# Expert loop of a two-block transformer: the down product of a block moved behind the up product of the next

## The chip, the cores and the metric

The program runs on one core of one Trainium2 chip. The metric is device time in microseconds (us) of one execution; lower is better. TensorE (PE) multiplies matrices and transposes, VectorE (DVE) and ScalarE (ACT) do elementwise work, GpSimd (POOL) issues the indirect transfers, and the queue of SyncE (SP) issues the weight transfers.

## The reference

Two transformer blocks run one after the other on 512 tokens of width 1024. The stage that matters is the mixture of experts at the end of the second block: 64 experts, 8 for each token, each expert two 1024x256 matrices (gate, up) and one 256x1024 matrix (down), in float32.

```python
def expert_block(args):
    toks, ws, e = args
    xb = u_pad[toks]
    hid = jax.nn.silu(xb @ we_gate[e]) * (xb @ we_up[e])
    return (hid @ we_down[e]) * ws[:, None]
```

Each result row is added to the row of its token. A shared expert, a residual and a norm follow.

## The kernel before, in words

Everything ahead of the expert loop is unchanged and takes the first 1900 us. The rest is a loop over 48 blocks of 128 rows. A block has two halves of 64 rows, and each half belongs to one expert. Even blocks use buffers with p = 0, odd blocks those with p = 1. The sorted list of halves is cut into four quarters; quarter 0 and 1 give the two halves of the even blocks, quarter 2 and 3 those of the odd blocks. So there are four places for weights ("lanes"), each with its own gate, up and down matrix (1 MB each), and lane c of a block is used again two blocks later. If the expert of that lane is then the same, nothing is loaded. If it is another, a "run" begins, and three transfers of 1024 KB bring the new weights. The inputs give 47 runs: four for blocks 0 and 1, two each for eight blocks (counted from 0: blocks 14, 17, 26, 29, 30, 34, 35 and 37), one each for 27 blocks, and none for eleven.

The parts of a block, with the names used from here on:

- T(b), `block_transposes` (L1238): eight 128x128 transposes of the gathered rows into two PSUM banks. It waits for the gather. ScalarE's `block_rows` (L1752) copies the banks to SBUF and counts `xT_done`.
- UP(b), `block_up` (L1259): gate and up product, 32 matmuls in pairs. It waits for the gate and up weights of the block and adds to `up_through`.
- Then ScalarE's `block_gate` (L1757, silu) and VectorE's `block_hidden` (L2333, product).
- HT(b), `hidden_transposes` (L1266): two transposes into bank 4, which VectorE's `block_hidden_T` (L2338) copies out and counts `hT_done`.
- DOWN(b), `block_down` (L1280): 16 matmuls in two halves. It waits for `hT_done` and for the down weights, and its second half adds to `down_through`. VectorE's `block_out` (L2345) scales the two banks.
- GpSimd scatters the result of block b to the rows of the output with an add (L676), copies a column of routing weights (L681) and gathers the rows of block b+2 (L663, L666), one after the other in its own order.

What sets the order around the change is written out by hand: each engine has its own list of these parts, and semaphores tie the lists together. SyncE's list is the one below. A run may be loaded when the block that used its lane last is through: gate and up wait for UP(b-2) (`up_through`), down waits for DOWN(b-2) (`down_through`). The three transfers of a run, and the runs, are issued strictly one after the other:

```python
for name, through, k, dst in (("we_gate", "up_through", KD, ...),
                              ("we_up", "up_through", KD, ...),
                              ("we_down", "down_through", 2, ...)):
    if not first:
        sp.wait_ge(S(f"{name}_in"), m * 16)
    sp.wait_ge(S(through), free)
    sp.nop(nofuse=True)
    sp.dma_start(...)
```

The change does not touch this list, nor GpSimd's.

Of the kernel before, what the change touches and what calls it, by code (L numbers as in the profile page):

```python
# [70 lines left out]
def two_blocks(nc, A, out_T, u_rows, y_rows):  # L71
# [7 lines left out]
    with ctx:  # L79
# [5 lines left out]
        def S(name):  # L85

            if name not in sems:
                sems[name] = ctx.enter_context(nc.semaphore(name))
            return sems[name]
# [625 lines left out]
        def _(pe):  # L715
# [516 lines left out]
            def block_transposes(b, p, gathers):  # L1232

                pe.wait_ge(S(f"x_gathered{p}"), gathers * 16)
                for half in range(2):
                    for q in range(4):
                        c = (4 * half + q) * P
                        ins = nc.tensor.transpose(banks[half][:, q * P:(q + 1) * P], moe["X"][:, p, c:c + P], ident)  # L1238
                    ins.then_inc(S("moe_tr"), 1)
# [10 lines left out]
            def block_up(b, p):  # L1250
                needed = loads_needed(b)
                pe.wait_ge(S("xT_done"), b * 2 + 2)
                for name in ("we_gate", "we_up"):
                    pe.wait_ge(S(f"{name}_in"), needed)
                out = banks[2 + p].rearrange("p (t n) -> p t n", n=FE)
                for k in range(KD):
                    for c in range(2):
                        gate_up = moe["gu"][:, 2 * p + c, :].rearrange("p (t k n) -> p t k n", t=2, n=FE)
                        ins = nc.tensor.matmul(rows_of(out, c), columns_of(moe["xT"][:, p, :], k, c), gate_up[:, :, k, :],  # L1259
                                               start=k == 0, stop=k == KD - 1)  # L1260
                ins.then_inc(S("up_through"), 1)

            def hidden_transposes(b, p):
                pe.wait_ge(S("moe_hid"), b + 1)
                for f in range(2):
                    ins = nc.tensor.transpose(banks[4][:, f * P:(f + 1) * P],  # L1266
                                              moe["hid"][:, p, :].rearrange("p (r f) -> p f r", f=2)[:, f, :], ident)
                ins.then_inc(S("moe_ht"), 1)

            def block_down(b, p):  # L1270
                needed = loads_needed(b)
                pe.wait_ge(S("hT_done"), b + 1)
                pe.wait_ge(S("we_down_in"), needed)
                for half in range(2):

                    pe.wait_ge(S("y_copied"), b * 2 + (2 * TT + half - 1))
                    for k in range(2):
                        for c in range(2):
                            at = k * D + 512 * half
                            ins = nc.tensor.matmul(rows_of(banks[5 + half], c), columns_of(moe["hidT"][:, p, :], k, c),  # L1280
                                                   moe["dn"][:, 2 * p + c, at:at + 512], start=k == 0, stop=k == 1)
                    ins.then_inc(S(("moe_y", "down_through")[half]), 1)
# [3 lines left out]
                                            max_val=MAX_BLOCKS // 2 - 1)  # L1286
            pairs = pairs_but_one + 1
            block_transposes(0, 0, 1)
            block_up(0, 0)
            block_transposes(1, 1, 1)  # L1290
            hidden_transposes(0, 0)
            block_down(0, 0)
            with pe.Fori(1, pairs) as i:


                for b, p in ((i * 2 + (-1), 1), (i * 2, 0)):
                    block_up(b, p)
                    block_transposes(b + 1, 1 - p, i + 1)
                    hidden_transposes(b, p)
                    block_down(b, p)  # L1300
            block_up(pairs_but_one * 2 + 1, 1)
            hidden_transposes(pairs_but_one * 2 + 1, 1)
            block_down(pairs_but_one * 2 + 1, 1)

# [12 lines left out]
        def _(act):  # L1317
# [167 lines left out]
            for p in range(FT):  # L1485
                for part in range(2):
                    i = 2 * p + part
# [261 lines left out]
            def block_rows(b, p):  # L1749
                for half in range(2):  # L1750
                    act.wait_ge(S("moe_tr"), b * 2 + (half + 1))
                    nc.scalar.activation(moe["xT"][:, p, 512 * half:512 * half + 512], banks[half][:, :], ACT.Copy)\  # L1752
                      .then_inc(S("xT_done"), 1)

            def block_gate(b, p):
                act.wait_ge(S("up_through"), b + 3)
                nc.scalar.activation(moe["sg"][:, p, :], banks[2 + p][:, 0:FE], ACT.Silu).then_inc(S("moe_sg"), 1)  # L1757
# [3 lines left out]
                                            max_val=MAX_BLOCKS // 2 - 1)  # L1761
            pairs = pairs_but_one + 1
            block_rows(0, 0)
            block_gate(0, 0)
            block_rows(1, 1)
            with act.Fori(1, pairs) as i:
                for b, p in ((i * 2 + (-1), 1), (i * 2, 0)):
                    block_gate(b, p)
                    block_rows(b + 1, 1 - p)
            block_gate(pairs_but_one * 2 + 1, 1)  # L1770
            squares("n6", lambda k: (S("h_done"), 4 * KD + k + 1))

# [2 lines left out]
        def _(dve):  # L1775
# [158 lines left out]
            for i in range(2 * FT):  # L1934
                p, part = divmod(i, 2)
# [139 lines left out]
            for g in range(SG):  # L2075
                s = g % 2
                for c in range(TT):
                    n = TT * g + c
                    b = n % 2
# [251 lines left out]
            def block_hidden(b, p):  # L2331
                dve.wait_ge(S("moe_sg"), b + 1)
                nc.vector.tensor_tensor(moe["hid"][:, p, :], moe["sg"][:, p, :], banks[2 + p][:, FE:2 * FE], ALU.mult)\  # L2333
                  .then_inc(S("moe_hid"), 1)

            def block_hidden_T(b, p):
                dve.wait_ge(S("moe_ht"), b + 1)
                nc.vector.tensor_copy(moe["hidT"][:, p, :], banks[4][:, 0:2 * P]).then_inc(S("hT_done"), 1)  # L2338

            def block_out(b, p, added):  # L2340
                dve.wait_ge(S("w_known"), b + 1)
                dve.wait_ge(S(f"y_added{p}"), added * 16)
                for half in range(2):
                    dve.wait_ge(S(("moe_y", "down_through")[half]), b + (1 + 2 * half))
                    nc.vector.tensor_scalar(moe["y"][:, p, 512 * half:512 * half + 512], banks[5 + half][:, :],  # L2345
                                            moe["wcol"][:, p:p + 1], None, ALU.mult).then_inc(S("y_copied"), 1)
# [6 lines left out]
                                            max_val=MAX_BLOCKS // 2 - 1)  # L2353
            pairs = pairs_but_one + 1
            block_hidden(0, 0)
            block_hidden_T(0, 0)
            block_out(0, 0, 1)
            with dve.Fori(1, pairs) as i:
                for b, p, added in ((i * 2 + (-1), 1, i), (i * 2, 0, i + 1)):
                    block_hidden(b, p)  # L2360
                    block_hidden_T(b, p)
                    block_out(b, p, added)
            block_hidden(pairs_but_one * 2 + 1, 1)
            block_hidden_T(pairs_but_one * 2 + 1, 1)
            block_out(pairs_but_one * 2 + 1, 1, pairs)
            for tt in range(TT):
# [99 lines left out]
```

## Time and profile before

| | |
|---|---|
| median of 3 runs | 2594.37 us (2594.13 to 2597.54) |
| profiled execution, its own time | 2594.37 us |
| its span | 2592.1 us |
| PE busy | 2343.6 us (90%) |
| expert loop on PE | from 1900.96 us (first T) to 2540.50 us (last DOWN starts) |

All times are us from the start of the span. In the timeline a row gives start, duration, engine, line, operation and, in brackets, how long the engine had been idle before and who ended it. The table by stretches gives for each stretch its length and the busy time of each engine, then the granted clock of TensorE (1.00 is 2.4 GHz), the busy share of the DMA engines and what they moved. The SP rows are the moments at which a weight transfer was issued; when it landed is seen only where an engine waited for it.

### The profile page before, as it was taken

How to read it: one execution, taken by the hardware profiler on the slowest of the kernel's cores; microseconds unless marked ns; L12 is line 12 of the kernel's file. 1: busy time of each engine (PE TensorE's matmuls, PEld its weight loads, DVE VectorE, ACT ScalarE, POOL GpSimd, SP SyncE). 2: the span in 40 equal slices, each digit the busy share in tenths (PEclk: the TensorE clock that was granted, in tenths of full speed). 3: DMA queues.
4: the chain of work that ended last, by engine and by line, in shares of the span. 5: the costliest groups of instructions: out<-in, count | busy, mean ns of one | idle time of the engine just before them, and what ended most of it. 6: DMA issues, size and time to landing. Idle time of an engine off the chain costs nothing.

```text
span 2592.1 us, 27700 instructions
## 1 busy us (share of the span) xinstructions
PE 2343.6 (90%) x10152; PEld 1474.2 (57%) x10153; DVE 1168.5 (45%) x1731; ACT 697.8 (27%) x1077; POOL 664.6 (26%) x417
## 2 busy tenths in 40 slices
PE   5999996899998988999999698999979989988994
PEld 3886343688877855687777575467433333333332
DVE  4545424369986044678888633012721111111113
ACT  3333335233333133333433232112311111100111
POOL 2331001234434322233333122022112222222220
PEclk8998668899998988999999799999999999999997
DMA  3323000135454212222222122121398788999853
GB/s 125 88 68 130 0 1 1 65 98 195 165 192 154 73 41 67 85 78 65 72 75 66 33 65 98 65 97 53 130 349 281 223 311 289 340 328 349 262 164 114
DMA packets 160650, 353.67 MB, mean 136 GB/s; under 512 B 9456, under 2 KB 96496, under 8 KB 142384
## 3 DMA queue, kind: packets, MB, share of 16 engines
q1 hardware_dynamic: 143280, 297.18, 32.3%
q0 software_dynamic: 16128, 51.06, 8.3%
q10 hardware_dynamic: 1152, 4.19, 0.4%
q8 instruction: 61, 1.00, 0.2%
q14 instruction: 29, 0.24, 0.0%
HBM read 326.19 MB, written 34.60 MB: 139 GB/s over the span
## 4 chain that ended last, share of the span: by engine, by line
PE 77%; DMA 9%; DVE 9%; ACT 2%; issue 2%; SPq 0%; POOL 0%; POOLq 0%; DVEq 0%; ACTq 0%
PE bank L728 26%; PE bank L1259 10%; PE bank L1002 7%; PE bank L719 7%; PE bank L1280 6%; DMA arena<-in_we_down 4%; PE bank L918 3%; PE bank L831 2%; PE bank L854 2%; PE bank L773 2%; DMA arena<-in_we_up 2%; PE bank L1238 1%; DVE hn L1797 1%; PE bank L737 1%; PE bank L1041 1%
## 5 line engine op out<-in xcount | busy, mean ns | idle before, releaser
L1259 PE MATMUL bank<-arena,hn 128*64 128x512 f32 x1536 | 348.7, 607 | 26.4 <-DMA arena<-in_we_up 25.7
L635 POOL TENSOR_TENSOR w_low_flat<-arena,in_high 128x1024 fp32r<-128x1024 f32 (+1 forms) x73 | 185.2, 2559 | 393.5 <-ACT in_high L1541 393.4
L1259 PEld LDWEIGHTS bank<-arena,hn 128*64 128x64 f32 x1536 | 117.8, 140 | 250.0 <-issue 248.9
L1280 PE MATMUL bank<-arena 128*64 128x512 f32 x768 | 175.4, 598 | 28.5 <-DVE arena L2338 26.1
L2333 DVE TENSOR_TENSOR inv<-inv,bank 128x256 f32<-128x256 f32 x48 | 20.2, 421 | 367.0 <-ACT inv L1757 367.0
L1757 ACT ACTIVATE inv<-bank 128x256 f32<-128x256 f32 x48 | 18.5, 385 | 556.6 <-PE bank L1259 556.6
L719 PE MATMUL bank<-arena 128*128 128x512 f32 x320 | 143.0, 606 | 6.5 <-DMA arena<-in_w_br_ssd 6.5
L619 POOL TENSOR_TENSOR w_low<-arena,w_high 128x2048 fp32r<-128x2048 f32 x22 | 102.7, 4669 | 169.3 <-ACT w_high L1460 169.3
L2345 DVE TENSOR_SCALAR sq<-bank,arena 128x512 f32<-128x512 f32 x96 | 72.1, 751 | 147.8 <-PE bank L1280 147.8
L1002 PE MATMUL bank<-in_x,in_high 128*128 128x512 f32 x336 | 135.5, 403 | 0.0
L728 PE MATMUL bank<-x_high,w_high 128*128 128x512 f32 x336 | 133.5, 397 | 0.6 <-POOL w_low L619 0.6
L1002 PE MATMUL bank<-in_x,w_low_flat 128*128 128x512 f32 x336 | 132.3, 394 | 0.0
L728 PE MATMUL bank<-x_high,w_low 128*128 128x512 f32 x336 | 132.3, 394 | 0.0
L728 PE MATMUL bank<-x_low,w_high 128*128 128x512 f32 x336 | 132.3, 394 | 0.0
L1002 PE MATMUL bank<-x_low,in_high 128*128 128x512 f32 x336 | 132.1, 393 | 0.0
L676 POOL DMA_INDIRECT y_halves<-sq,rows_out x48 | 76.4, 1591 | 204.6 <-DVE sq L2345 204.6
L1280 PEld LDWEIGHTS bank<-arena 128*64 128x64 f32 x768 | 52.4, 136 | 118.4 <-issue 117.7
L719 PEld LDWEIGHTS bank<-arena 128*128 128x128 f32 x320 | 62.2, 195 | 82.1 <-issue 81.4
L1928 DVE SCALAR_TENSOR_TENSOR arena<-arena,small 128x512 f32<-128x512 f32 x84 | 101.6, 1210 | 3.0
L598 POOL TENSOR_TENSOR w_low<-arena,z_w_high 128x2048 fp32r<-128x2048 f32 (+2 forms) x15 | 64.9, 4327 | 140.2 <-ACT z_w_high L1351 140.2
L728 PE MATMUL bank<-in_x,in_high 128*128 128x512 f32 x232 | 95.2, 410 | 3.1 <-DVE arena L2135 1.7
L2060 DVE SCALAR_TENSOR_TENSOR arena<-bank,cols,arena 128x511 f32<-128x511 f32 (+2 forms) x96 | 71.9, 749 | 49.7 <-ACT arena L1615 47.4
(421 smaller groups left out, 4870.6 us busy)
## 6 DMA issues: line engine op xcount, KB each, us to landing
arena<-in_we_gate SPq DMA_DIRECT2D x47, 1024.0 KB
arena<-in_we_up SPq DMA_DIRECT2D x47, 1024.0 KB
arena<-in_we_down SPq DMA_DIRECT2D x47, 1024.0 KB, 7.6
arena<-in_w_in SPq DMA_DIRECT2D x40, 1024.0 KB, 5.4
arena<-in_w_ada SPq DMA_DIRECT2D x12, 2048.0 KB, 8.1
arena<-in_w_up SPq DMA_DIRECT2D x22, 1024.0 KB, 10.9
arena<-in_w_in SPq DMA_DIRECT2D x18, 512.0 KB, 4.7
arena<-in_w_out SPq DMA_DIRECT2D x4, 2048.0 KB, 7.9
```

The costliest lines, as they stand in the source:

```text
L619: pool_eng.tensor_tensor(up_low(pair), w, up_high(pair).bitcast(f32), ALU.subtract)\
L635: pool_eng.tensor_tensor(in2_tile(j, "low"), in2_tile(j, "whole"), in2_tile(j, "high").bitcast(f32), ALU.subtract).then_inc(S("w_low"), 1)
L676: pool_eng.indirect_dma_start(y_rows, bass.IndirectOffsetOnAxis(rows_out[p][:, :], 0), moe["y"][:, p, :], None, compute_op=ALU.add).then_i ...
L719: ins = nc.tensor.matmul(out, w(k), rhs(k), start=first and k == 0, stop=last and k == nk - 1)
L728: ins = nc.tensor.matmul(out, w, x, start=k == 0 and n == 0, stop=k == KD - 1 and n == 2)
L918: ins = nc.tensor.matmul(banks[t % 7][:, :], w, x, start=k == 0 and n == 0, stop=k == FT - 1 and n == 2)
L1002: ins = nc.tensor.matmul(banks[i % 2][:, :], w[:, k, :], x, start=k == 0 and n == 0, stop=k == KD - 1 and n == 2)
L1259: ins = nc.tensor.matmul(rows_of(out, c), columns_of(moe["xT"][:, p, :], k, c), gate_up[:, :, k, :], start=k == 0, stop=k == KD - 1)
L1280: ins = nc.tensor.matmul(rows_of(banks[5 + half], c), columns_of(moe["hidT"][:, p, :], k, c), moe["dn"][:, 2 * p + c, at:at + 512], start= ...
L1928: ins = nc.vector.scalar_tensor_tensor(out, w[:, k, :], C_ACT[:, k:k + 1], out, ALU.mult, ALU.add)
L2060: nc.vector.scalar_tensor_tensor(buf[:, back:T], banks[i % 2][:, 0:T - back], col("conv_w2", (3 - back) * 32 + ch), buf[:, back:T], ALU.mu ...
L2345: nc.vector.tensor_scalar(moe["y"][:, p, 512 * half:512 * half + 512], banks[5 + half][:, :], moe["wcol"][:, p:p + 1], None, ALU.mult).the ...
```

## The change

On PE a block's order was UP(b), T(b+1), HT(b), DOWN(b). Now it is HT(b-1), T(b+1), UP(b), DOWN(b-1): the down product of a block comes after the up product of the next one. A wait on `xT_done` is added ahead of T(b+1), because T(b+1) writes the banks that ScalarE must have emptied of block b. ScalarE copies the rows of block b+1 ahead of the silu of block b, and VectorE copies the transposed hidden rows of b-1, multiplies those of b, and scales the output of b-1.

```diff
             block_transposes(0, 0, 1)
+            pe.wait_ge(S("xT_done"), 2)
+            block_transposes(1, 1, 1)
             block_up(0, 0)
-            block_transposes(1, 1, 1)
-            hidden_transposes(0, 0)
-            block_down(0, 0)
             with pe.Fori(1, pairs) as i:
                 for b, p in ((i * 2 + (-1), 1), (i * 2, 0)):
+                    hidden_transposes(b + (-1), 1 - p)
+                    pe.wait_ge(S("xT_done"), b * 2 + 2)
+                    block_transposes(b + 1, 1 - p, i + 1)
                     block_up(b, p)
-                    block_transposes(b + 1, 1 - p, i + 1)
-                    hidden_transposes(b, p)
-                    block_down(b, p)
+                    block_down(b + (-1), 1 - p)
+            hidden_transposes(pairs_but_one * 2, 0)
             block_up(pairs_but_one * 2 + 1, 1)
+            block_down(pairs_but_one * 2, 0)
             hidden_transposes(pairs_but_one * 2 + 1, 1)
             block_down(pairs_but_one * 2 + 1, 1)
...
             block_rows(0, 0)
+            block_rows(1, 1)
             block_gate(0, 0)
-            block_rows(1, 1)
             with act.Fori(1, pairs) as i:
                 for b, p in ((i * 2 + (-1), 1), (i * 2, 0)):
+                    block_rows(b + 1, 1 - p)
                     block_gate(b, p)
-                    block_rows(b + 1, 1 - p)
...
             block_hidden(0, 0)
-            block_hidden_T(0, 0)
-            block_out(0, 0, 1)
             with dve.Fori(1, pairs) as i:
-                for b, p, added in ((i * 2 + (-1), 1, i), (i * 2, 0, i + 1)):
+                for b, p in ((i * 2 + (-1), 1), (i * 2, 0)):
+                    block_hidden_T(b + (-1), 1 - p)
                     block_hidden(b, p)
-                    block_hidden_T(b, p)
-                    block_out(b, p, added)
+                    block_out(b + (-1), 1 - p, i)
```

PE's list in the loop body, second block of the pair, before. `bank<-arena,hn` is UP, `bank<-shp,hn` is T, `bank<-shp,inv` is HT and `bank<-arena` is DOWN; the rows without MATMUL fetch and compute the register values that the waits use.

```order
L1259 MATMUL bank<-arena,hn 64x512 [waits we_up_in,we_gate_in,xT_done]
L1259 MATMUL bank<-arena,hn 64x512 x15
L1238 MATMUL bank<-shp,hn 128x128 [waits x_gathered1]
L1238 MATMUL bank<-shp,hn 128x128 x7
L1264 REGISTER_ALU
L1266 MATMUL bank<-shp,inv 128x128 [waits moe_hid]
L1266 MATMUL bank<-shp,inv 128x128
L1248 TENSOR_LOAD shp
L1248 ISA x2
L1276 REGISTER_ALU [waits we_down_in,hT_done]
L1280 MATMUL bank<-arena 64x512 [waits y_copied]
```

DOWN(b) stands right behind HT(b). The same block after the change, first the part up to the start of UP(b):

```order
L1266 MATMUL bank<-shp,inv 128x128 [waits moe_hid]
L1266 MATMUL bank<-shp,inv 128x128
L1297 ISA
L1238 MATMUL bank<-shp,hn 128x128 [waits x_gathered1,xT_done]
L1238 MATMUL bank<-shp,hn 128x128 x7
L1248 ISA
L1248 TENSOR_LOAD shp
L1248 ISA x2
L1259 MATMUL bank<-arena,hn 64x512 [waits we_up_in,we_gate_in,xT_done]
```

HT here is that of block b-1. Then, still on PE after the change, from UP(b) on:

```order
L1259 MATMUL bank<-arena,hn 64x512 x15
L1248 TENSOR_LOAD shp
L1248 ISA x2
L1276 REGISTER_ALU [waits we_down_in,hT_done]
L1280 MATMUL bank<-arena 64x512 [waits y_copied]
L1280 MATMUL bank<-arena 64x512 x3
```

The product that waits for `hT_done` is DOWN(b-1) and stands behind the 32 matmuls of UP(b), no longer right behind its two transposes. With it moves the addition to `down_through`, on which SyncE's third transfer of a run waits.

## Rows read from the trace of the kernel before

**Rows 1.** The head of the page.

```profile
span 2592.1 us, 27700 instructions
```

**Rows 2.** Waits from 1840 to 2520 us: engine line, awaited: total us, times, longest.

```profile
PE bank L1259 <- DMA arena<-in_we_up: 25.7, 8, 7.4
...
PE bank L1280 <- DVE arena L2338: 24.9, 42, 0.6
```

**Rows 3.** Timeline of block 19, which waits for no transfer, with ScalarE and VectorE.

```profile
2151.13 7.04 PE L1259 MATMUL bank<-arena,hn 128*64 128x512 f32 x32
...
2158.10 1.09 PE L1238 MATMUL bank<-shp,hn 128*128 128x128 f32 x8
2158.21 0.38 ACT L1757 ACTIVATE inv<-bank 128x256 f32<-128x256 f32 x1 [10.88 <-PE bank L1259]
...
2158.63 0.42 DVE L2333 TENSOR_TENSOR inv<-inv,bank 128x256 f32<-128x256 f32 x1 [6.53 <-ACT inv L1757]
...
2160.21 3.65 PE L1280 MATMUL bank<-arena 128*64 128x512 f32 x16 [0.60 <-DVE arena L2338]
...
2163.68 7.04 PE L1259 MATMUL bank<-arena,hn 128*64 128x512 f32 x32
```

**Rows 4.** Weight transfers issued around block 19 (one run for block 20, one for 21).

```profile
2151.54 0.34 SPq L558 DMA_DIRECT2D arena<-in_we_down  x1
...
2158.42 0.35 SPq L558 DMA_DIRECT2D arena<-in_we_gate  x1
```

**Rows 5.** Weight transfers issued for block 14, which needs two runs (UP(14) starts at 2081.87).

```profile
2063.11 0.35 SPq L558 DMA_DIRECT2D arena<-in_we_gate  x1
...
2068.79 0.34 SPq L558 DMA_DIRECT2D arena<-in_we_down  x1
2071.70 0.34 SPq L558 DMA_DIRECT2D arena<-in_we_gate  x1
2072.31 0.34 SPq L558 DMA_DIRECT2D arena<-in_we_up  x1
```

**Rows 6.** Sum over eight stretches: UP before a two-run block to that block's UP.

```profile
sum 127.59, PE 97.17 PEld 36.90 DVE 23.25 ACT 11.76 POOL 32.18; mean PE 12.15 PEld 4.61 DVE 2.91 ACT 1.47 POOL 4.02
```

**Rows 7.** Stretches: first run's down issue to UP start, six two-run blocks.

```profile
2107.44:2123.43 15.99, 11.73 (x59) 4.37 (x55) 2.90 (x5) 1.47 (x3) 5.03 (x7) 0.95 1.02 388
...
2342.49:2355.37 12.88, 11.72 (x59) 4.37 (x55) 2.67 (x5) 1.47 (x3) 3.24 (x5) 1.00 1.01 361
...
sum 85.55, PE 70.35 PEld 26.20 DVE 17.16 ACT 8.82 POOL 23.00; mean PE 11.72 PEld 4.37 DVE 2.86 ACT 1.47 POOL 3.83
```

**Rows 8.** UP after a wait of 3.67 and of 7.39 us.

```profile
2123.43 9.64 PE L1259 MATMUL bank<-arena,hn 128*64 128x512 f32 x32 [3.67 <-DMA arena<-in_we_up]
...
2375.53 9.88 PE L1259 MATMUL bank<-arena,hn 128*64 128x512 f32 x32 [7.39 <-DMA arena<-in_we_up]
```

**Rows 9.** Stretches from an UP that ran long to the next UP; there are four.

```profile
2123.43:2138.58 15.15, 14.55 (x59) 5.42 (x60) 1.60 (x3) 1.47 (x3) 1.45 (x3) 0.83 0.32 82
...
sum 59.13, PE 56.74 PEld 21.71 DVE 6.39 ACT 5.88 POOL 7.25; mean PE 14.19 PEld 5.43 DVE 1.60 ACT 1.47 POOL 1.81
```

**Rows 10.** The stretch of block 19.

```profile
2151.13:2163.68 12.55, 11.95 (x60) 4.63 (x58) 2.35 (x4) 1.47 (x3) 3.25 (x5) 1.00 0.98 326
```

**Rows 11.** GpSimd after DOWN(18), which ends as UP(19) begins.

```profile
2152.91 1.60 POOL L676 DMA_INDIRECT y_halves<-sq,rows_out  x1 [3.82 <-DVE sq L2345]
...
2153.97 0.74 POOL L681 COPY arena<-arena 128x1 f32 x1
...
2159.38 0.18 POOL L663 CAST rows_in<-arena 128x1 uint32 x1 [4.67 <-PE bank L1238]
...
2160.38 1.06 POOL L666 DMA_INDIRECT hn<-u_rows,rows_in  x1 [0.82 <-POOL rows_in L663]
```

**Rows 12.** The scatter (L676), from issue to landing.

```profile
DMA to landing us min/median/max: 6.1/7.6/11.0
```

**Rows 13.** The weight transfers (L558), from issue to landing.

```profile
DMA to landing us min/median/max: 5.1/7.6/11.4
```

More of the change, by code:

```diff
@@ L2355, in _ @@
             block_hidden(0, 0)
-            block_hidden_T(0, 0)
-            block_out(0, 0, 1)
             with dve.Fori(1, pairs) as i:
-                for b, p, added in ((i * 2 + (-1), 1, i), (i * 2, 0, i + 1)):
+                for b, p in ((i * 2 + (-1), 1), (i * 2, 0)):
+                    block_hidden_T(b + (-1), 1 - p)
                     block_hidden(b, p)
-                    block_hidden_T(b, p)
-                    block_out(b, p, added)
+                    block_out(b + (-1), 1 - p, i)
+            block_hidden_T(pairs_but_one * 2, 0)
             block_hidden(pairs_but_one * 2 + 1, 1)
+            block_out(pairs_but_one * 2, 0, pairs)
             block_hidden_T(pairs_but_one * 2 + 1, 1)
```

## The prediction, made before the changed kernel was run

> **What bounds the kernel now.** I read the head of the page first: the span is 2592.1 us [rows 1] beside 2594.37 us for the same execution, so 2.3 us lie outside it. That execution is also the median of the runs shown, so the sum below needs no correction but these 2.3 us. About 0.2% (5 us) is what a measurement of this kernel can tell from no change.
>
> Then the waits of the expert loop [rows 2]. Two concern PE. It waited 42 times for VectorE's copy of the transposed hidden rows, 0.6 us each, 24.9 us in all; this is the wait that the change aims at. And it waited 8 times for up weights, 25.7 us in all and up to 7.4 at once.
>
> The timeline of an undisturbed block gives the slots in which PE works [rows 3]: UP from 2151.13 to 2158.10, 6.97 us; T and HT from there to 0.60 before 2160.21, 1.51 us; the wait of 0.60; DOWN from 2160.21 to 2163.68, 3.47 us. The block takes 12.55 us, of which 11.95 are work. PE bounds such a block, but not by far: over the same stretch the DMA engines are busy 0.98 of the time at 326 GB/s [rows 10]. In a block that needs two runs they moved up to 388 GB/s and PE waited for them [rows 7]. So the question is what the new order does to the moments at which weights can be asked for.
>
> Last come the issues of weights. The down transfer for block 20 goes out at 2151.54, 0.41 us after DOWN(18) ends (its end is where UP(19) starts), and the gate transfer of the next run at 2158.42, 0.3 us after UP(19) ends [rows 3, 4]. Both are issued the moment that their lane is free, and SyncE's list is strictly in order.
>
> **The part that is removed: the wait of 0.6 us.** HT(b) is now followed by T and UP, 8 us of work, and the copy of 0.44 us hides under them. Ahead of HT stands what needed UP: silu and product end at 2158.63 + 0.42 = 2159.05, 0.95 us after UP ended [rows 3]; DOWN(b-1), 3.47 us, now covers that. ScalarE's copies move ahead of the silu, but in both orders they run while PE is in UP. The wait added on `xT_done` is for copies that were made a block earlier: 0. The register loads of L1248 now sit between T and UP. They were hidden behind products before, and I cost them at 0; without cover each would take some 0.3 to 0.6 us, half to all of the gain. So an undisturbed block can fall from 12.55 to 11.95, and that is the whole benefit, at most 47 x 0.6 = 28 us.
>
> **The part that is moved: `down_through`.** Let d be the end of the DOWN slot of block b-2, after which a down matrix for block b may be loaded. Before, d was 1.51 + 0.60 + 3.47 = 5.6 us behind the end of UP(b-2). Now DOWN(b-3), HT, T and the whole of UP(b-1) come first: 3.47 + 1.51 + 6.97 + 3.47 = 15.4 us. The down matrix itself is not in a hurry, since DOWN(b) has moved as well. What is queued behind its transfer on SyncE is: the gate and up transfers of the next run.
>
> For a block with two runs, UP(b) needs both. Block 14 shows the sequence [rows 5]: gate of its first run at 2063.11, when UP(12) was through; down of the first run at 2068.79; gate and up of the second run only then, at 2071.70 and 2072.31, 2.9 and 3.5 us after the down; UP(14) at 2081.87. In the new order UP(b) could start at d + 1.51, but the second run is not even issued until about d + 3.3. So every such block gets a wait which no longer overlaps with any product.
>
> How long from d until both are there? I call it W. The six two-run blocks that do not directly follow another give, from the first run's down issue to the start of UP, 85.55 / 6 = 14.3 us, from 12.88 to 15.99 [rows 7]; with the 0.41 to the issue this is W = 14.7 (13.3 to 16.4). In these cases the first run's gate and up were still in flight. They now go out earlier relative to d, so W should be at the short end or under it. From below: the three weight transfers of 1.05 MB and about 1.05 MB of gather and scatter (128 rows of 4 KB each) at the 388 GB/s of the busiest stretch need 4.2 / 0.388 = 10.8 us, W = 11.2. I take 13.0, near the 13.3 of the least burdened one, and keep 11.2 to 16.4.
>
> From the UP before such a block to its own UP: 6.97 + 3.47 + 13.0 = 23.4 us. Eight are 187.5 us. The same eight stretches took 127.6 us [rows 6]. That is +59.9 us.
>
> **The clock.** After the waits of 3.67 and 7.39 us UP took 9.64 and 9.88 us instead of 7.04, with the granted clock of the first of these stretches at 0.83, so part of it ran at the lower of the two levels, 1.2 GHz [rows 8, 9]. Four UPs paid that, 59.13 - 4 x 12.55 = 8.9 us together [rows 9]. The new waits are some 13.0 - 1.5 = 11.5 us at each of the eight blocks. I take 2.5 us for each (1.7 to 2.9): 20.0 - 8.9 = +11.1 us. The Trainium skill, in TensorE: Matmul & The Clock Gate, section HAM oscillation, describes the same thing as a rule: a kernel whose matmuls wait for a transfer each time starts each group of them at the low clock. By that rule the penalty is paid at all eight; the rows above agree for the long waits.
>
> **The other blocks.** 47 stretches minus these 8 leave 39. At most each gives 0.6 us, 23 us. But in a block with one run, down of the previous run, gate and up now go out together behind d of the block before, where before the down had its own time. By the same W, UP(b) would start W after the end of DOWN(b-3), which is allowed up to 1.51 + 6.97 + 3.47 + 1.51 = 13.5 us after it. With W = 13.0 it is just hidden; where it isn't, two blocks together take W + 10.4 us.
>
> GpSimd's list moves in the same way. In its loop each gather stands behind the scatter and the copy of an earlier block. The scatter of block b-2 must now wait for the later DOWN(b-2), and the gather for block b+2 is next in the list. (Here d is the end of DOWN(b-2) again.) The copy of L681 ends at 2153.97 + 0.74, 3.6 us after d, and the gather starts 1.0 + 0.2 us after that, at about d + 4.6 [rows 11]. T(b+2) is due at d + 1.51 + 6.97 + 3.47 + 0.5 = d + 12.5, so the gather has 7.9 us. Before it was issued 1.3 us after T(b) and had until T(b+2), over 22 us. The trace has no landing time for it. The nearest rows are the scatter, of the same size and the same issuer, 6.1 to 11.0 us with a median of 7.6, and the weights, 5.1 to 11.4 [rows 12, 13]. At the median it is just in time; at 11.0 it is 3 us late, half of it per block. The Trainium skill, DMA: Bandwidth & Descriptors, section Two DMAs through the same engine are not ordered, says that descriptors of one queue start in order; by that the gather is held up by the scatter issued 3 us ahead of it, and such a wait would be the rule. No row here shows it.
>
> So in the 27 blocks with one run both conditions are met with little to spare. I take 0.45 us for each of the 39, -17.5 us, between -23 and +17.
>
> **Ends.** At the start T(1), 1 us of it, comes ahead of UP(0), and HT(0) waits 0.95 us for silu and product with no DOWN before it. At the end one wait of 0.9 falls away. I take +1 us (0 to 3).
>
> **Sum.** 59.9 + 11.1 - 17.5 + 1 = +54.5 us. Span 2592.1 + 54.5 = 2646.6; with 2.3 outside, 2649 us. Its bounds: W at 11.2 and 16.4 moves it by -14 and +27; the clock by -6 and +3; the other blocks by -6 and, at the large W, up to +35.
>
> **Rivals.**
>
> *Only the 0.6 us goes (faster).* If the down issue did not hold the second run back, or the extra burst were hidden, 8 waits of 25.7 us would stay and 46 x 0.6 = 27.6 us go, less some 3 us that the waits for weights swallow: 2594.4 - 25 = 2569 us. For it: PE is busy 0.95 of a block, and the wait is real. It needs W so small that eight stretches of 10.4 + W, with the clock, cost less than 127.6 + 8.9 + 17.5 = 154 us: W under about 6.5. The gate of the second run is issued 3.3 us after d, and no weight transfer landed in under 5.1 us [rows 13]; the smallest W seen is 13.3. Chance 0.05.
>
> *The burst reaches the single-run blocks.* W stays at the mean of 14.7 or above, say 15.5, since the bytes per block are the same in less time. Then single-run blocks take (15.5 + 10.4) / 2 = 13.0 us, 0.4 more than before, 27 x 0.4 + 12 x (-0.6) = +4 instead of -17.5, and the eight waits 2.5 us longer each, +20: 2649 + 21 + 20 = 2690 us. For it: DMA already at 0.98 [rows 10]. Against: those 0.98 came with 326 GB/s and the engines can do 388 [rows 7]. Chance 0.18.
>
> *The gathers come late.* With 11.0 us to landing a pair of blocks takes 4.6 + 11.0 + 1.0 + 6.97 + 3.47 = 27.0 us, 13.5 each, +0.95 in 27 blocks, +26 instead of -12 there: 2649 + 38 = 2687 us. Chance 0.09.
>
> *PE's wait is exchanged for another.* The register loads come to light ahead of UP, 0.45 us each, and the 17.5 us do not come: 2666 us. Chance 0.05; it lies within the forecast's range.
>
> **How the numbers follow.** The forecast has 0.63, with its own range 2625 to 2680. For 8 in 10 the range must take in most of the two rivals above it: 2622 to 2692. Faster by over 0.2%: 0.05, all from the first rival; within 0.2%: 0.02; slower: 0.93.
>
> **What would show it.** In the waits of the loop: no line for L1280 on L2338 (or a few us), and L1259 on `in_we_up` eight times 10 to 13 us, some 92 us. In the SP rows: at block 14 a down issue just after the end of DOWN(12), now behind UP(13), and the second gate 2.9 us later. The UPs after it 9.5 to 10 us long. Single-run blocks 12.0 to 12.2 us apart. POOL: gather about 4.6 us after a DOWN's end. The prediction is wrong if the eight waits stay under 7 us each, if they are more than eight, or if T (L1238) waits for its gather in many blocks.

## The result, and the profile after the change

The changed kernel takes 2679.35 us (median of 4 runs, 2678.31 to 2686.08) against 2594.25 us of the kernel before on the same chips (4 runs). The ratio is 1.0333, with a 95% interval of 1.0312 to 1.0353: 3.3% slower. The prediction said 2649 us with a range of 2622 to 2692.

The head of the page of the kernel after:

```profile
span 2675.8 us, 27707 instructions
```

The span was 2592.1 us [rows 1], so it grew by 83.7 us.

The waits of the kernel after from 1840 to 2610 us; the columns are engine and line, what was awaited, us in all, times, longest:

```profile
PE bank L1259 <- DMA arena<-in_we_up: 101.4, 8, 13.5
PE bank L1238 <- DMA hn<-u_rows,rows_in: 34.1, 19, 9.2
```

Set beside [rows 2], three things are to be seen. The 24.9 us in 42 waits for the transposed hidden rows are gone. The waits for up weights are still eight, but 101.4 us instead of 25.7. And there is a new line: T waits 19 times for its gather. Two of those waits, 9.20 and 2.15 us, lie ahead of the loop (before it was one of 8.50), and 17 in it make 22.7 us.

The next fence is the timeline of the kernel after around UP(14), the first block with two runs, with PE, SP and POOL rows in order of time (rows that do not bear on it are left out), and then of three other places.

```profile
2072.34 7.09 PE L1259 MATMUL bank<-arena,hn 128*64 128x512 f32 x32
2074.25 0.34 SPq L558 DMA_DIRECT2D arena<-in_we_gate  x1
2074.86 0.34 SPq L558 DMA_DIRECT2D arena<-in_we_up  x1
2079.25 3.60 PE L1280 MATMUL bank<-arena 128*64 128x512 f32 x16
2082.79 0.50 PE L1266 MATMUL bank<-shp,inv 128*128 128x128 f32 x2
2083.10 0.34 SPq L558 DMA_DIRECT2D arena<-in_we_down  x1
2084.46 1.59 POOL L676 DMA_INDIRECT y_halves<-sq,rows_out  x1 [7.71 <-DVE sq L2347]
2084.63 1.06 PE L1238 MATMUL bank<-shp,hn 128*128 128x128 f32 x8 [1.34 <-DMA hn<-u_rows,rows_in]
2086.01 0.35 SPq L558 DMA_DIRECT2D arena<-in_we_gate  x1
2086.61 0.34 SPq L558 DMA_DIRECT2D arena<-in_we_up  x1
2087.20 1.06 POOL L666 DMA_INDIRECT hn<-u_rows,rows_in  x1 [0.82 <-POOL rows_in L663]
2090.10 0.34 SPq L558 DMA_DIRECT2D arena<-in_we_down  x1
2098.73 8.77 PE L1259 MATMUL bank<-arena,hn 128*64 128x512 f32 x32 [13.03 <-DMA arena<-in_we_up]
...
2166.11 7.09 PE L1259 MATMUL bank<-arena,hn 128*64 128x512 f32 x32
2173.03 3.60 PE L1280 MATMUL bank<-arena 128*64 128x512 f32 x16
2176.57 0.51 PE L1266 MATMUL bank<-shp,inv 128*128 128x128 f32 x2
2176.91 1.04 PE L1238 MATMUL bank<-shp,hn 128*128 128x128 f32 x8
2177.87 7.09 PE L1259 MATMUL bank<-arena,hn 128*64 128x512 f32 x32
...
2010.65 1.07 PE L1238 MATMUL bank<-shp,hn 128*128 128x128 f32 x8 [2.39 <-DMA hn<-u_rows,rows_in]
2011.65 7.09 PE L1259 MATMUL bank<-arena,hn 128*64 128x512 f32 x32
...
2203.09 1.09 PE L1238 MATMUL bank<-shp,hn 128*128 128x128 f32 x8 [2.50 <-DMA hn<-u_rows,rows_in]
2204.43 8.78 PE L1259 MATMUL bank<-arena,hn 128*64 128x512 f32 x32 [0.26 <-ACT hn L1754]
```

Read it from d, the end of the DOWN(12) slot at 2082.7. The down transfer of the first run goes out 0.4 us later, the gate and up transfers of the second run 2.9 and 3.5 us behind it, in the rhythm of [rows 5]. PE runs out of work when T(15) ends at 2085.7, before the second gate is even issued, and has to wait 13 us; UP(14) starts at 2098.73, 16.0 us after d. The rows from 2166.11 to 2177.87 are a block that waits for nothing: 11.76 us instead of the 12.55 of [rows 10]. The last four are two gathers that came late and the UPs behind them, one of normal length and one long.

The table by stretches of the kernel after: first the stretch from the UP before a two-run block to that block's UP, for block 14 and as the sum over all eight; then the part of it from the first run's down issue to the UP. The columns are length, busy time of PE, PEld, DVE, ACT and POOL, clock, DMA share and GB/s.

```profile
2072.34:2098.73 26.39, 12.02 (x60) 4.56 (x59) 2.25 (x4) 2.22 (x5) 6.33 (x10) 0.81 1.00 348
sum 207.06, PE 101.57 PEld 39.09 DVE 18.02 ACT 16.08 POOL 41.67; mean PE 12.70 PEld 4.89 DVE 2.25 ACT 2.01 POOL 5.21
...
2083.10:2098.73 15.63, 1.26 (x11) 0.89 (x9) 0.89 (x2) 1.09 (x2) 3.17 (x5) 0.67 0.99 360
sum 114.88, PE 9.39 PEld 7.03 DVE 7.10 ACT 8.69 POOL 25.33; mean PE 1.17 PEld 0.88 DVE 0.89 ACT 1.09 POOL 3.17
```

The eight stretches take 207.06 us where they took 127.59 [rows 6]: +79.5 of the 83.7 us are there. Inside them PE works for 1.17 us of each 14.4 between the down issue and the UP. The rest of the loop, 39 stretches and the last block, together became 1.6 us shorter, and the parts ahead of the loop and behind it 4.9 and 0.9 us longer. Of the 4.9, 1.6 lie ahead of the first T, where nothing was changed.

### The profile page after: what moved, and what is told of

The parts are those of the page before. It is cut to its first block, busy times and chain, and to the rows that moved or that the text cites. A ratio compares the mean times of both kernels' runs of the same rounds, so it can differ in the third digit from the quotient of the medians.

```text
span 2675.8 us, 27707 instructions
## 1 busy us (share of the span) xinstructions
PE 2351.1 (88%) x10152; PEld 1474.8 (55%) x10153; DVE 1163.4 (43%) x1731; ACT 696.7 (26%) x1077; POOL 663.5 (25%) x417
## 4 chain that ended last, share of the span: by engine, by line
PE 72%; DMA 11%; DVE 9%; issue 3%; ACT 2%; POOL 1%; SPq 1%; POOLq 0%; DVEq 0%; ACTq 0%
PE bank L728 23%; PE bank L1259 11%; PE bank L1002 7%; PE bank L719 6%; PE bank L1280 5%; DMA hn<-u_rows,rows_in 4%; DMA arena<-in_we_up 3%; PE bank L918 3%; PE bank L854 2%; PE bank L831 2%; PE bank L773 2%; DMA arena<-in_w_up 2%; DVE arena L1930 1%; DVE hn L1799 1%; PE bank L737 1%
## 5 line engine op out<-in xcount | busy, mean ns | idle before, releaser
L1259 PE MATMUL bank<-arena,hn 128*64 128x512 f32 x1536 | 363.9, 629 | 102.1 <-DMA arena<-in_we_up 101.4
L676 POOL DMA_INDIRECT y_halves<-sq,rows_out x48 | 76.3, 1590 | 537.4 <-DVE sq L2347 329.8
L1759 ACT ACTIVATE inv<-bank 128x256 f32<-128x256 f32 x48 | 18.4, 383 | 437.0 <-PE bank L1259 437.0
L1754 ACT ACTIVATE hn<-bank 128x512 f32<-128x512 f32 x96 | 52.4, 595 | 217.4 <-PE bank L1238 217.4
## 6 DMA issues: line engine op xcount, KB each, us to landing
arena<-in_we_up SPq DMA_DIRECT2D x47, 1024.0 KB, 10.2
```

The source lines that it names most:

```text
L676: pool_eng.indirect_dma_start(y_rows, bass.IndirectOffsetOnAxis(rows_out[p][:, :], 0), moe["y"][:, p, :], None, compute_op=ALU.add).then_i ...
```

## The experiments

Times of the kernel before on the chips of these runs were 2589.5 to 2591.0 us; all ratios are to those. Two theories stood against each other. A: SyncE's strict list does it; the down transfer waits for the later DOWN, and the second run's gate and up wait behind it. B: GpSimd's list does it (late gathers), or the DMA engines do, in which case moving the issues would not help.

**The cause alone, in the old order.** The kernel before, but each down transfer also waits until the UP of the block before is through:

```diff
+                later = sp.snap(free + 1)
 ...
+                        if name == "we_down":
+                            sp.wait_ge(S("up_through"), later)
                         sp.wait_ge(S(f"{name}_in"), m * 16)
```

> The kernel before, all engines' lists as they were, but the down transfer of a run for block b also waits for UP(b-1), 6.97 us behind DOWN(b-2), where the change puts it. Theory A: this alone brings the eight waits to about 14.7 us from that point less the 5.6 us until UP(b) could start, 8 to 10 us each, 65 to 80 us in all against 25.7, and 8 to 12 us more at the low clock; the 0.6 us waits stay. Span 2635 to 2660. Rival B: the loads were late only because PE got through its blocks faster, and with the old order they stay hidden: under 2605.

It took 2636.5 us, ratio 1.0175 (1.0148 to 1.0202). The waits of this kernel, and its stretches from the down issue to UP (block 14 and the sum of eight):

```profile
PE bank L1261 <- DMA arena<-in_we_up: 59.1, 9, 8.6
...
2084.03:2095.61 11.58, 4.84 (x26) 1.97 (x24) 2.35 (x4) 1.26 (x3) 3.23 (x5) 0.88 0.94 353
sum 95.92, PE 38.70 PEld 15.71 DVE 18.77 ACT 10.04 POOL 25.86; mean PE 4.84 PEld 1.96 DVE 2.35 ACT 1.25 POOL 3.23
```

A down transfer that is itself in no hurry, held back for a later event, makes the kernel 1.75% slower with PE's order untouched. The waits are those for up weights, at the same eight blocks and at block 1. They came out at 59 us instead of 65 to 80, and the span of 2632.0 us lies just under the 2635 to 2660 expected by theory A, far from the 2605 of rival B. The second reading is more useful: from the down issue to the UP this kernel needs 95.92 / 8 = 12.0 us, the changed kernel 114.88 / 8 = 14.4. Length times GB/s gives what was moved: here a mean of 4.2 MB in such a stretch, in the changed kernel 4.8 MB. In the changed kernel the scatter goes out 1.4 us after the down issue of block 14 and the gather 4.1 us after it; here the gather goes out 2.0 us after it and the scatter only 7.1 us after it, 4.5 us ahead of UP.

**The down transfer behind the next gate and up.** The changed kernel, but SyncE issues the gate and up of run m+1 ahead of the down of run m:

```diff
-            load_run(0, True)
-            with sp.Fori(1, runs) as m:
-                load_run(m)
+            load(0, ("we_gate", "we_up", "we_down"), True)
+            load(1, ("we_gate", "we_up"))
+            with sp.Fori(1, last_run) as m:
+                load(m + 1, ("we_gate", "we_up"))
+                load(m, ("we_down",))
+            load(last_run, ("we_down",))
 ...
```

> The changed order, with SyncE's list shifted: the down transfer of a run is issued behind the gate and up transfers of the next run. GpSimd's list as in the change. Theory A (the eight waits come from the down transfer that stands ahead of the second run's gate and waits for a DOWN that now comes after the next UP): the eight waits of 101 us fall to 20 to 35 us, with some 10 us less at the low clock; three blocks whose next run comes three blocks later (10, 17, 37) now get their down weights late and wait 8 to 12 us in DOWN, +30 us; waits for gathers stay. Span about 2630 (2615 to 2645). Rival B (bandwidth): the eight waits stay over 70 us, span above 2665.

It took 2615.24 us, ratio 1.0097 (1.0067 to 1.0127), 64 us less than the changed kernel. Its waits, and its timeline around the first one for down weights:

```profile
PE bank L1287 <- DMA arena<-in_we_down: 30.8, 3, 10.4
PE bank L1266 <- DMA arena<-in_we_up: 11.9, 2, 6.4
...
2005.76 0.34 SPq L560 DMA_DIRECT2D arena<-in_we_gate  x1
...
2041.04 0.34 SPq L560 DMA_DIRECT2D arena<-in_we_gate  x1
2041.64 0.34 SPq L560 DMA_DIRECT2D arena<-in_we_up  x1
2044.47 0.35 SPq L560 DMA_DIRECT2D arena<-in_we_down  x1
2051.21 5.75 PE L1287 MATMUL bank<-arena 128*64 128x512 f32 x16 [10.42 <-DMA arena<-in_we_down]
```

101.4 us of waits for up weights are now 11.9, less than the 20 to 35 that theory A expected, and the span in the profile is 2608.7 where it had 2615 to 2645. In their place stand three waits of 10.2 to 10.4 us for down weights, and no more than three. In the rows the next run's gate could only be issued 35 us after the one before (2005.76, 2041.04), because its lane was not free for three blocks, and the down transfer was held behind it until 2044.47. This fixed list also has a limit that these inputs do not reach: with a longer gap between two runs it would wait for a product that itself waits for the down transfer.

**The same, decided for each run.** SyncE compares the blocks in which two consecutive runs come free:

```diff
+            with sp.Fori(1, last_run) as m:
+                own = ...    # block that frees the lane of run m+1
+                back = ...   # block that frees the lane of run m
+                with sp.If(own > back + 1):
+                    load(m, ("we_down",))
+                load(m + 1, ("we_gate", "we_up"))
+                with sp.If(own <= back + 1):
+                    load(m, ("we_down",))
 ...
```

It ran alone, and in a second kernel together with GpSimd's list shifted so that a gather stands one scatter earlier.

> The changed order with only SyncE's list mended (down of a run behind the next run's gate and up where that run belongs to the same or the next block), GpSimd's list as in the change. It separates the two mended lists: against the form with both, only the gathers are late again. Theory A: the three down waits of 10 us seen with the plain shift are gone, waits for gathers 15 to 25 us and two to five UPs at the low clock come back; span 2590 to 2605. If gathers and weights only exchange waits (as the run with GpSimd's list alone suggests), the span is within 6 us of the form with both, 2577.

> The changed order with both lists mended: GpSimd gathers first, and SyncE issues the down transfer of a run behind the next run's gate and up only where that run belongs to the same or the next block, else ahead of it (a comparison of two numbers of the plan decides, with some more register work on SyncE). Theory A: the eight waits at 20 to 50 us, no late down weights, hardly a wait for gathers, undisturbed blocks 11.76 us apart: span 2555 to 2585, so faster than the kernel before by up to 1.4%. Rival B (bandwidth): not under 2600, since the same bytes must come in less time.

Alone it took 2578.04 us, ratio 0.9961 (0.9944 to 0.9977); with GpSimd's list 2574.78 us, ratio 0.9930 (0.9905 to 0.9954). Both are faster than the kernel before. The second has the lowest ratio of the study, but the two intervals overlap. The waits of the first:

```profile
PE bank L1250 <- DMA hn<-u_rows,rows_in: 29.2, 9, 10.0
PE bank L1271 <- DMA arena<-in_we_up: 21.7, 4, 11.7
```

and of the second:

```profile
PE bank L1274 <- DMA arena<-in_we_up: 37.5, 7, 13.2
PE bank L1253 <- DMA hn<-u_rows,rows_in: 10.8, 2, 8.3
```

So with SyncE's list alone mended the changed order loses 98 us of its span (2675.8 to 2577.6), more than the 83.7 that it had cost: the cost sits in SyncE's list, as theory A has it. But theory A had expected 2590 to 2605 us of the run with that list alone, and this was too high. What came is the other expectation, that gathers and weights only exchange waits: GpSimd's shift takes 18.4 us from the waits for gathers and adds 15.8 us to those for weights, and the span stays, 2576.9, within the 2555 to 2585 that theory A expected of both.

**GpSimd's list alone.** The changed kernel, with only the shift of the gathers:

```diff
-                gather(i * 2, 0)
-                scatter(i * 2 + (-3), 1, i)
-                weights(i * 2 + (-1), 1)
+                gather(i * 2 + 4, 0)
+                scatter(i * 2, 0, i + 1)
+                weights(i * 2 + 2, 0)
 ...
```

> The changed order, with GpSimd's list shifted by one scatter: each gather is issued before the scatter that waits for the late DOWN, so as early as before the change. Theory A (the gathers wait in GpSimd's list, the weights in SyncE's list, two separate costs): the 17 waits of T for a gather inside the loop (22.7 us) and three UPs at the low clock behind them (4.9 us) go, the eight waits for up weights stay at about 100 us; span 2648 to 2656 against 2675.8. Rival B (the DMA engines are simply full, the order of lists does not matter): the waits for gathers are exchanged for longer or more waits for weights, span stays above 2668.

It took 2668.16 us, ratio 1.0295 (1.0270 to 1.0320). Its span is 2659.5 us in the profile and about 2666 in the median run, above the 2648 to 2656 expected by theory A and under the 2668 of rival B, so neither expectation was met. Waits, and one row of a block with one run:

```profile
PE bank L1262 <- DMA arena<-in_we_up: 123.6, 20, 14.9
...
1985.76 7.09 PE L1262 MATMUL bank<-arena,hn 128*64 128x512 f32 x32 [1.36 <-DMA arena<-in_we_up]
```

The gather waits of the loop, 22.7 us, are gone, but the waits for up weights grew by 22.2 us: the eight large ones are now 12.8 to 14.9 us, and twelve new ones of 0.4 to 1.6 us stand in blocks with one run. Eleven of these twelve are blocks in which T had waited for its gather, by about as much in sum. So the weights there may have been late all along, hidden behind the late gather; that they are late only because the gathers now go out earlier is not ruled out.

**Can the kernel before gain from either idea?** Three kernels in the old order: gate and up of both runs of a block ahead of its first down; the transposed hidden rows in two banks and two copies, so that DOWN starts after the first (to attack the 0.6 us where it is); and both.

```diff
+                with sp.If(own > back):
+                    load(m, ("we_down",))
+                load(m + 1, ("we_gate", "we_up"))
+                with sp.If(own <= back):
+                    load(m, ("we_down",))
 ...
```

```diff
-                nc.vector.tensor_copy(moe["hidT"][:, p, :], banks[4][:, 0:2 * P]).then_inc(S("hT_done"), 1)
+                for f in range(2):
+                    dve.wait_ge(S("moe_ht"), b * 2 + (f + 1))
+                    nc.vector.tensor_copy(moe["hidT"][:, p, f * P:(f + 1) * P], banks[4 + 3 * f][:, 0:P])\
+                      .then_inc(S("hT_done"), 1)
```

> The kernel before with only SyncE's list changed: where two runs belong to the same block, the gate and up transfers of both are issued ahead of the first one's down. Theory A (the list, not the engines, makes the second run late): the eight waits fall from 25.7 us to 5 to 15 us, those of isolated two-run blocks go and those of blocks 30 and 35, right behind another, stay in part; with 3 to 6 us less at the low clock the span falls by 12 to 25 us, to 2567 to 2580. Rival B (bandwidth): the waits stay at 20 us or more, span within 6 us of before.

> The kernel before with the 0.6 us wait attacked in another way, the order of UP and DOWN untouched: the two transposes of the hidden rows go to two banks, VectorE copies the first while PE makes the second, and DOWN starts its k = 0 products after the first copy. The wait falls by about the 0.25 us of the second transpose, to 0.3 to 0.4 us, or to 0.1 at best: span 10 to 20 us less, of which the two-run blocks give back up to 3. down_through comes no later, so both theories expect no new waits for weights.

> Both edits on the kernel before: SyncE's list for two runs of one block, and the split copy. Theory A: the two gains add up, 22 to 40 us, span 2552 to 2570, so it may pass the mended form of the changed order (2577). If the DMA engines were the limit, the sum would be smaller than the parts.

The first took 2604.31 us, ratio 1.0057 (1.0043 to 1.0072), slower, where theory A expected it to be faster by 12 to 25 us and rival B within 6 us of before. The second took 2587.52, ratio 0.9996 (0.9987 to 1.0005), no change where 10 to 20 us were expected. Both together took 2597.53, ratio 1.0036 (1.0022 to 1.0049), where 22 to 40 us less were expected. Waits of the first and, in the second fence, waits of the second with three rows of one of its blocks:

```profile
PE bank L1271 <- DMA arena<-in_we_up: 33.2, 6, 12.4
PE bank L1292 <- DMA arena<-in_we_down: 4.0, 4, 1.5
```

```profile
PE bank L1282 <- DVE arena L2341: 20.5, 46, 0.6
PE bank L1259 <- DMA arena<-in_we_up: 26.6, 8, 7.5
...
2144.07 0.51 PE L1266 MATMUL bank<-shp,inv 128*128 128x128 f32 x2
2144.50 0.49 DVE L2341 COPY arena<-bank 128x128 f32<-128x128 f32 x2 [0.48 <-PE bank L1266]
2145.04 3.65 PE L1282 MATMUL bank<-arena 128*64 128x512 f32 x16 [0.46 <-DVE arena L2341]
```

With both runs first, the waits at blocks 14, 26, 29 and 34 went, but 2.76 and 3.68 us appeared one block later (15 and 27), and the two blocks that directly follow another two-run block wait 12.36 and 11.40 (before 6.64 and 7.39). The split copy shortened each wait only from 0.6 to about 0.45. In the rows the first half copy starts 0.43 us after the start of HT; in the kernel before the one whole copy started 0.55 us after it (2159.65 against 2159.10); the two halves together take 0.49 us instead of 0.42; and DOWN starts 0.05 us after the second half has ended, not after the first. So DOWN did not begin beside the second copy as intended, and why is open. In the run with both weights first I had priced the wait that goes and not what is next.

**The rest of the waits.** In the kernel with both lists mended seven waits of 37.5 us are left. SyncE fetches three numbers for each group of transfers, and the gate stands about 5 us behind a down. The last kernel fetches the numbers of three runs ahead of the waits, so that the gate stands 1 to 2.6 us behind the down around block 14; the work on registers then lies between an up and its down, 7 us apart:

```diff
+            with sp.Fori(1, before_last) as m:
+                this, next_one, ahead = numbers(m), numbers(m + 1), numbers(m + 2)
+                with sp.If(next_one[3] <= this[3] + 1):
+                    load(this, down_only)
+                with sp.If(ahead[3] > next_one[3] + 1):
+                    load(next_one, down_only)
+                load(ahead, up_to_up)
 ...
```

> After the change, with GpSimd's list shifted and SyncE's down transfer behind the next gate and up wherever the next run is free within one block, as in e_both_if; in addition SyncE fetches the numbers of a run one run earlier, so that fewer register loads stand between a down issue and the gate behind it. In e_both_if seven waits for up weights were left in the loop, 37.5 us, six of 3.3 to 5.3 and one of 13.2. Theory A: the six come from SyncE's issue being late by its own register work, 2 to 3 us each; then they shrink by about 2 us each, the sum falls to 22 to 28 us and the span from 2577 to 2562 to 2568. Rival B: the six are bytes that do not arrive sooner (the DMA engines are already full in these blocks); then the sum stays at 33 to 38 us and the span at 2574 to 2580. Rival C: gate and up asked for earlier collide with the down transfer of the run before and the waits grow or turn into waits for down weights; span above 2582.

It took 2580.96 us, ratio 0.9971 (0.9960 to 0.9983), so 0.4% more than the kernel with both lists mended; the span in its profile, of its fastest run, is 2575.8 us. Waits and two rows:

```profile
PE bank L1283 <- DMA arena<-in_we_up: 45.5, 9, 10.5
...
2339.39 7.09 PE L1283 MATMUL bank<-arena,hn 128*64 128x512 f32 x32 [3.06 <-DMA arena<-in_we_up]
2361.74 8.68 PE L1283 MATMUL bank<-arena,hn 128*64 128x512 f32 x32 [10.52 <-DMA arena<-in_we_up]
```

The waits did not shrink, they are 8 us more; five of the six other ones grew by 0.8 to 2.8 us, and the 13.2 of block 35 became 10.5 and a 3.06 at block 34. The span is as rival B said, the growing waits are those of rival C, and theory A is refuted: earlier issues brought nothing. That in this arrangement the bytes are short and no longer the moment of issue fits this, but was not tested by itself. A stretch of 15 us at block 14 in the kernel with both lists mended, nearly all of it ahead of the wait, reads

```profile
2057.00:2072.00 15.00, 14.37 (x76) 5.79 (x70) 3.82 (x7) 2.50 (x5) 3.44 (x6) 1.00 1.01 357
```

with the DMA engines busy throughout while PE works. Two runs for one block are 6 MB of weights, and a block leaves 11.76 us. Whether fewer bytes or another placement of the scatters would go further was not tried.

## Why the direction was right, and which term was off

**The wait of 0.6 us: as predicted, and the gain a little larger.** No wait on VectorE's copy is left in the loop but one of 0.8 at its end. An undisturbed block takes 11.76 us and not the 11.95 predicted: T starts 0.34 us behind the start of HT, and the slot of the two is 1.30 us long where it was 1.51. The saving is 0.79 us, not 0.6, and the register loads, which one rival had come to light, cost nothing in such a block. One reading was wrong without a cost: before the change ScalarE's copies did not run while PE was in UP, but behind it (at 2158.79, where UP(19) had ended at 2158.10); after it they do, but for their first 0.3 us.

**Where the weights are asked for: as predicted.** Eight waits in the eight blocks named, none elsewhere, the down issue 0.4 us after d, the second gate 2.9 us behind it. The runs of SyncE's list show that the order of that list alone decides between -0.4% and +3.3%.

**W: the term that was mis-sized.** The prediction took 13.0 us from d to UP where the stretches of before gave 14.7 as a mean [rows 7], with the argument that the first run's gate and up would be earlier and leave the DMA engines free. They did go out earlier (at block 14 the gate 8.5 us ahead of d, before 5.3), but W was 16.0, 14.1, 13.9, 14.6, 14.2, 14.3, 15.0 and 15.7: mean 14.7 again, 117.8 us in all where the prediction had 8 x 13.0 = 104.0. So 13.8 us are missing from the sum. The step that failed is its count of bytes and their rate, 4.2 MB at 388 GB/s as a lower end and the choice near the least burdened stretch. In the new order 4.8 MB pass at a mean of 334 GB/s. The six stretches of [rows 7] had moved 5.2 MB at a mean of 365: the argument that less would be in flight was right, but the rate fell with it, and that the mean is the same as before is in part chance. The scatter and the gather of [rows 11] both go out between the down issue and the UP, and so does the second run's own down (2090.10). The run of the cause alone, in which 4.2 MB pass at a mean of 349 GB/s, needed 12.0 us from issue to UP, W = 12.4. It has the same transfers there, with the scatter later; that the scatter is what makes the difference was not tested, and stays open.

**The clock: near in size, not in each part.** The prediction had 2.5 us for each of eight UPs, 20.0, less the 8.9 of before [rows 9]. The eight took 8.64 to 9.95 us and not the 9.5 to 10 named, 17.5 above 7.09. Four others ran long as well: UP(0) as before, and three behind waits for gathers (as at 2204.43), which add 4.9 and were not foreseen. Together 13.5 net instead of 11.1. The rule of the Trainium skill that was quoted (TensorE: Matmul & The Clock Gate, HAM oscillation) holds here for all eight waits, which were 11.8 to 13.5 us long.

**The other blocks: half of the gain.** Predicted were -17.5 us. What the rest of the loop shows is -1.6 with the clock in it; 16.3 of the long UPs' 22.4 us lie there, 7.4 more than before, so -9.0 without it. The 0.79 us in 38 blocks make -30; 18.7 us of gather waits outside the eight stretches took most of that. The 12.0 to 12.2 us that were named for blocks with one run were not seen as such: they took 11.76, or more where the gather was late. The forecast had put the gather *just in time*; it landed in 4.0 to 12.5 us, median 8.8:

```profile
DMA to landing us min/median/max: 4.0/8.8/12.5
```

It had 7.9. So the rival of the late gathers was partly real, 17 waits of mean 1.3 us, not 27 times 0.95. The prediction had named T waiting in many blocks as a sign of being wrong, and this sign is there. The other sentence from the Trainium skill (DMA: Bandwidth & Descriptors, Two DMAs through the same engine are not ordered) says that descriptors of one queue start in order but are pipelined. The reading that the prediction drew from its first half, a gather held up by the scatter, would have made the wait the rule; it came in 17 of 46 blocks. Of the burst in single-run blocks nothing was seen directly: no such block waited for weights, though with the gathers moved away twelve did. By their sum both rivals were too high.

**Ends: +1 was too little.** The second T ahead of UP(0) waited 2.15 us for its gather and took 1.94 us, at a granted clock of 0.50, instead of 1 us. That and the tail cost 4.2 us.

The differences add up: 13.8 for W, 2.4 for the clock, 8.5 for the other blocks, 3.2 for the ends, 1.6 ahead of the loop make 29.5; measured 83.7 - 54.5 = 29.2.

## What to carry to other kernels

When a change delays an event, look up every list that waits for it, and ask what stands *behind* the waiting instruction there; here the transfer that waited was in no hurry and the two behind it cost 3.3%. Take the size of such a wait from stretches of the trace that hold it, and discount it only by bytes and a rate that both fit the new order; count all transfers that the same event releases, the scatter and the gather too. A reordering and the lists that feed it belong together: with SyncE's list put in the matching order the same change is worth 0.4% (0.7% with GpSimd's list as well) instead of costing 3.3%.

## What I had not expected of the hardware

Whether an UP runs at the low clock does not follow from the length of its wait alone. In the last kernel the UP at 2339.39 ran its 7.09 us after a wait of 3.06; in the changed kernel, waits of 1.71 and 2.50 us ahead of T were followed by UPs of 8.78, waits of 1.68 and 2.39 in the same place by UPs of 7.09.

The same 1 MB transfer from the same queue takes very different times. From the second up's issue to the UP that waited for it, block 14 took 12.1 us in the changed kernel and 8.1 us in the one with the cause alone (2087.54 to 2095.61); the means of the eight blocks are 10.8 and 8.5. What is issued around it does not settle it: in the kernel with the cause alone, block 29 has its gather 1.9 us and its scatter 7.0 us behind the first down, as block 14 has, and the second down later than that (6.8 against 5.1 us), and still took 10.5 us (2301.31 to 2311.83).
